# Spatial products one by one among the dense products, gate product ahead of the normalisation, first scores one product later

### What is the reference?

```python
h = x @ w_in + b_in                     # -> q | k | v | z (u, v halves) | gate_a | gate_g
y_a = SWA_GQA(q, k, v, sinks) @ w_branch_attn       # window 128, 16 heads of 64, 4 key heads
u, v = split(gelu(z)); v = layer_norm(v)
y_g = (u * (tril(w_s) @ v + b_s)) @ w_branch_gmlp   # per chunk of 128 tokens, 8 groups of 128 channels
x = layer_norm(alpha * x + (sigmoid(gate_a) * y_a + sigmoid(gate_g) * y_g) @ w_out)
x = layer_norm(alpha * x + square(relu(x @ w_up)) @ w_down)
```

### What does the change do?

One generator, `middle`, now gives the order of the part from the end of zu up to the first queries, and TensorE, ScalarE and VectorE all follow it. Spatial products stand singly behind one dense product each, the first token half ahead of the second, where before both halves of a channel group stood together; they begin before the last zu and end among the queries. They take banks 6 and 7 in turn by channel group. In each attention step VectorE does the branch ("gx") or query eviction ahead of the sum "dn_". The first scores of a group stand behind the first of the second-half queries; the row maxima of the first two units wait for the last "sb", whose buffers they use.

```diff
+def middle(g):
+    sps = [("sp", gi, th) for th in range(2) for gi in range(8)]
+    ks = [("k", c, ip) for c in range(2) for ip in K_PARTS[g]]
+    vs = [("v", b0) for b0 in V_FROM[g]]
+    qs = [("q", e, 0) for e in range(8)]
+    zus = [("zu", e, th) for e in range(8) for th in range(2)]
+    if g == 0:
+        yield from zus[:12]
+        yield ("cbias",)
+        yield zus[12]
+        for u in zus[13:] + ks + vs + qs:
+            yield u
+            if sps and u[1:] not in ((0, "h"), (1, "h")):
+                yield sps.pop(0)
+    else:
+        for i in (6, 7):
+            yield ("zv", i, 0)
+            yield ("zv", i, 1)
+            yield zus[2 * i - 8]
+            yield zus[2 * i - 7]
+        for n, u in enumerate(zus[8:] + ks + vs + qs):
+            yield u
+            if sps and n >= 3:
+                yield sps.pop(0)
...
 def pe_order(g):
-    if g == 0:
-        mid = [("sp", 0), ks[0], ("sp", 1), ks[1], ks[2], ("sp", 2), ks[3], ks[4], ("sp", 3), ks[5], ("sp", 4), vs[0], vs[1], ("sp", 5), vs[2],
-               ("sp", 6), vs[3], ("sp", 7), vs[4]]
-    else:
-        mid = [ks[0], ("sp", 3), ks[1], ("sp", 4), ks[2], ("sp", 5), ks[3], ("sp", 6), vs[0], vs[1], ("sp", 7), vs[2], vs[3]]
-    for u in mid:
-        if u[0] == "sp":
-            yield ("sp", u[1], 0)
-            yield ("sp", u[1], 1)
-        else:
-            yield u
-    for e in range(8):
-        yield ("q", e, 0)
+    yield from middle(g)
     steps, rest = att_parts()
     for t in range(NT):
-        if t < NU and t % 2 == 0:
+        if 0 < t < NU and t % 2 == 0:
             yield ("S", t)
         yield from steps[t][0]
+        if t == 0:
+            yield ("S", t)
...
 def dve_order(g):
+    for u in middle(g):
+        if u[0] == "sp":
+            yield ("sa",) + u[1:]
+            yield ("sb",) + u[1:]
+        elif u[0] == "v":
+            yield ("vx2", u[1])
+        elif u[0] == "q" and u[1:] in Q_ON_DVE:
+            yield ("qx",) + u[1:]
...
-        if 0 <= t - 2 < NU and t - 2 not in T_ON_ACT:
-            yield ("ct", t - 2)
+        yield from dense(steps[t][0])
         if 0 <= c < NU:
             yield ("dn_", c)
-        yield from dense(steps[t][0])
-        if 0 <= c < NU:
             yield ("rc", c)
             yield ("ml", c)
...
 def plan_banks(g, order, first):
-        if kind == "S" and u[1] == 0:
+        if u == ("q", 0, 1):
             ring, i = [6, 7], 0
...
-            banks[u] = 6 + u[2]
+            banks[u] = 6 + u[1] % 2
...
                         if t >= 2:
                             dve.wait_ge(*at("act", g, "ex", t - 2, sub))
+                        else:
+                            dve.wait_ge(*at("dve", g, "sb", 7, 1))
```

More of the change, by code:

```diff
@@ L75, in pe_order @@
                 yield ("zp", th, half, kp, b4)
-        for e in range(8):
[L77 to L80, removed]
-    else:
[L82 to L85, removed]
+    else:
+        for i in range(6):
+            yield ("zv", i, 0)
+            yield ("zv", i, 1)
             if i >= 4:
@@ L160, in act_order @@
         yield ("w00",)
-    zg = [("zg", blk) for blk in range(NB)]
     if g == 0:
[L163 to L166, removed]
-    else:
-        for i in range(11):
-            if i < 8:
-                yield zg[i]
+        for blk in range(NB):
+            yield ("zg", blk)
+    else:
+        for i in range(6):
+            yield ("zg", i)
             if i >= 3:
@@ L173, in act_order @@
                 yield ("zu", i - 3, 1)
-    for c in range(2):
-        for ip in K_PARTS[g]:
+    for u in middle(g):
+        if u[0] == "zu" and (g == 0 or u[1] >= 3):
+            yield u
+            if g and u[2] and u[1] < 5:
+                yield ("zg", u[1] + 3)
+        elif u[0] == "k":
+            if g and u[1:] == (0, 0):
+                yield ("vh", 0)
             for half in range(2):
                 for i in range(2):
[L178 to L189, removed]
+                    yield ("kx",) + u[1:] + (half, i)
+        elif u[0] == "v":
+            if u[1]:
+                yield ("vl", u[1])
+            yield ("vh", u[1])
+        elif u[0] == "q" and u[1:] not in Q_ON_DVE:
+            yield ("qx",) + u[1:]
     def dense(part):
@@ L257, in dve_order @@
             yield ("cb", gi)
+        yield ("sk0",)
+        yield ("sk1",)
     else:
@@ L610, in tq_ @@
         def tq_(g, gi, th):
-            return scr[:, (16 * g + 2 * gi + th) % 3, :]
+            return scr[:, (16 * g + 8 * th + gi) % 3, :]
         def ms_(g, t):
@@ L1197, in _ @@
                         dve.wait_ge(*at("dve", 0, "cb", gi))
-                        if 2 * gi + th >= 3:
-                            dve.wait_ge(*at("dve", g, "sb", (2 * gi + th - 3) // 2, (2 * gi + th - 3) % 2))
+                        no = 8 * th + gi
+                        if no >= 3:
+                            dve.wait_ge(*at("dve", g, "sb", (no - 3) % 8, (no - 3) // 8))
                         if g:
-                            i = (16 * g + 2 * gi + th) % 3
+                            i = (16 * g + no) % 3
                             n = 8 * g - 1 - (8 * g - 1 - i // 2) % 3
```

### Where does the old version spend its time?

One profiled execution on the slowest core, in us unless ns is written; L12 is line 12 of the kernel. 1 busy time (PEld: TensorE's weight loads), 2 busy tenths in 40 slices (PEclk: granted clock), 3 DMA queues, 4 the chain that ended last, 5 costly groups with the idle time before them and its releaser, 6 DMA issues.

```text
span 1024.7 us, 17116 instructions; the slowest of 8 cores (1023.2 to 1024.7 us)
## 1 busy us (share of the span) xinstructions
PE 1003.6 (98%) x5910; PEld 495.6 (48%) x5910; DVE 574.6 (56%) x1204; ACT 387.3 (38%) x621; POOL 106.6 (10%) x177
## 2 busy tenths in 40 slices
PE   8999999999999999999999999999999999999996
PEld 3446555544444444444444645555444444444443
DVE  4877667746785312344486827775486842134354
ACT  0447777731324200331133657775223430023212
POOL 4120000000110000001122000000010100010024
PEclk9999999999999999999999999999999999999998
DMA  9996244253788903953196622544277565087022
GB/s 156 181 185 113 30 72 67 43 145 71 139 144 152 149 6 46 163 80 83 62 183 115 107 42 43 84 75 86 68 136 133 83 124 82 1 126 121 1 83 82
DMA packets 20630, 98.85 MB, mean 96 GB/s; under 512 B 2369, under 2 KB 3265, under 8 KB 12098
## 3 DMA queue, kind: packets, MB, share of 16 engines
q0 software_dynamic: 13200, 73.14, 46.1%
q1 hardware_dynamic: 7346, 24.61, 7.1%
HBM read 162.50 MB, written 8.39 MB: 167 GB/s over the span
## 4 chain that ended last, share of the span: by engine, by line
PE 93%; DVE 3%; issue 2%; ACT 0%; POOL 0%; DVEq 0%; POOLq 0%; ACTq 0%
PE ps L718 62%; PE ps L936 21%; PE ps L762 3%; PE ps L848 2%; PE ps L835 1%; DVE scr L1248 1%; PE ps L739 1%; PE ps L914 1%; PE ps L879 1%; PE ps L869 1%; PE ps L870 1%; PE ps L793 1%; DVE scr L1204 1%; POOL scr L1497 0%; DVE den L1277 0%
## 5 line engine op out<-in xcount | busy, mean ns | idle before, releaser
L718 PE MATMUL ps<-reg,ring 128*128 128x512 bf16 x1536 | 344.7, 379 | 0.3 <-issue 0.3
L718 PE MATMUL ps<-xT_s,ring 128*128 128x512 bf16 x1104 | 251.2, 377 | 0.0
L718 PEld LDWEIGHTS ps<-reg,ring 128*128 128x128 bf16 x1536 | 147.5, 98 | 173.5 <-issue 2.6
L936 PE MATMUL ps<-ring,reg 128*128 128x512 bf16 x992 | 214.8, 379 | 0.0
L1078 ACT ACTIVATE scr<-ps 128x512 f32<-128x512 f32 x128 | 76.2, 597 | 255.8 <-PE ps L718 252.5
L718 PEld LDWEIGHTS ps<-xT_s,ring 128*128 128x128 bf16 x1104 | 103.2, 98 | 115.0 <-issue 2.8
L936 PEld LDWEIGHTS ps<-ring,reg 128*128 128x128 bf16 x992 | 97.1, 98 | 117.0
L1343 DVE SCALAR_TENSOR_TENSOR reg<-ps,scr 128x512 bf16<-128x512 f32 x128 | 88.3, 691 | 113.5 <-ACT scr L1078 113.5
L1426 POOL TENSOR_TENSOR lst<-lst,mhalf 128x1 f32<-128x1 f32 x48 | 45.1, 939 | 327.2 <-DVE lst L1113 226.9
L1248 DVE CUSTOM_DVE_ANT_1 scr<-ps,lnbuf 128x384 f32<-128x384 f32 x128 | 65.7, 551 | 21.6 <-PE ps L835 21.3
L1445 POOL DMA_DIRECT2D ring<-wst x62 | 34.1, 554 | 357.7 <-PE ps L718 225.3
(11 more groups left out here) (113 smaller groups left out, 853.9 us busy)
## 6 DMA issues: line engine op xcount, KB each, us to landing
ring<-wst POOLq DMA_DIRECT2D x62, 1024.0 KB, 11.1
regK<-x SPq DMA_DIRECT2D x16, 512.0 KB, 6.0
y<-scr SPq DMA_DIRECT2D x15, 512.0 KB, 2.6
lnbuf<-lnrep SPq DMA_DIRECT2D x4, 1024.0 KB, 10.1
xT_s<-xt POOLq DMA_DIRECT2D x2, 1024.0 KB, 21.5
ring<-wz POOLq DMA_DIRECT2D x2, 1024.0 KB, 10.5
ring<-wz POOLq DMA_DIRECT2D x7, 256.0 KB, 17.4
xT_s<-xt POOLq DMA_DIRECT2D x7, 256.0 KB, 15.9
```

What stands on the lines that cost most here:

```text
L718: r = eng.matmul(out, lhsT=lhs(k), rhs=rhs(k), start=(k == 0), stop=(k == 7))
L936: r = eng.matmul(ps[:, b + half, :], lhsT=hreg[fi // 8][:, th, fi % 8, bb * 128:(bb + 1) * 128], rhs=wd(g, fh * 4 + qt)[:, fi % 4, half * ...
```

### How long did it take before?

| what | value |
|---|---|
| median of 3 runs | 1026.22 us (1026.04 to 1219.76) |
| profiled execution, its own time | 1026.22 us |
| span of its slowest core (all: 1023.2 to 1024.7 us) | 1024.7 us |
| TensorE (PE) busy | 1003.6 us, 98% of the span |
| VectorE (DVE), ScalarE (ACT) busy | 574.6 us, 387.3 us |
| chain that ended last: share of PE, of VectorE | 93%, 3% |
| VectorE, first and second operation of a spatial product (L1204, L1214), x32 each | 745 ns, 684 ns |
| VectorE, values (L1221, two blocks), branch (L1298), row maxima of half a unit (L1248) | 686 ns, 688 ns, 551 ns |
| eight dense query products from 90.92 us on TensorE | 13.98 us |

### Faster or slower?

The edit cost 0.91% of the run time.

The changed kernel takes 1035.24 us (median of 4 runs, 1034.83 to 1129.89) against 1026.13 us for the kernel before beside it; the ratio is 1.0091, with a 95% interval of 1.0071 to 1.0111. It is 9.1 us slower. In the longest run of either kernel (1129.89 and 1219.76 us) the cores of one die had a lower clock, and ratios here leave such runs out.

The account below looks back on a forecast made before the run. TensorE, busy 98% of the span, sets the end, so only gaps can be won. Gains of 2, 1 and 2 + 1 us sum to 6 us: 1026.2 - 6 = 1020.2, predicted 1020.8 us, range 1017.8 to 1024.8 us.

Parts of the forecast that it names:

- the waits of TensorE in the old profile: TensorE's waits on row maxima, normalisation, spatial evictions and a query eviction: 8.2 us, 0.8% of the span, the gaps within reach.
- three parts of the change: Spatial products one by one, 2 us won; later first scores, 1 us; gate product first, 2 and 1 us.
- some gap elsewhere: Allowance for a gap turning up at an unnamed place, moving the forecast from 1020.2 to 1020.8 us.
- The strongest way to the other side: All 32 spatial products wait singly for banks, 0.45 us each: 14 us against 4 us won, near 1036 us; no own chance.
- VectorE keeps pace: Single spatial products: VectorE needs 1.43 us each against TensorE's 1.95 us, except beside value evictions, which the second bank absorbs.
- The gate product ahead of the normalisation: Attention steps: normalisation and next maxima come about 0.6 us sooner, winning 2 of 3.1 us and 1 of 2.5 us.
- the single spatial products with their banks: Spatial products between dense ones: stalled pairs held TensorE 1.34 us instead of 0.45 us; 2 us won by spacing them.
- the later first scores: Second group's first scores: a query product of 1.73 us covers their 1.0 us wait for a query eviction; 1 us won.

### Why was the prediction wrong?

**The main cause.** The change also moved the two small operations on the attention sinks ahead of the first spatial eviction on VectorE. They wait for a transfer of 4 KB that lands at about 81.5 us. VectorE takes its list in order and stood from 65.7 to 81.6 us, both spatial banks stayed full, and TensorE waited 13.6 us for one of them; the matmuls behind the wait ran at 1.2 instead of 2.4 GHz at first, which cost about 2 us more. With these two operations put back and the rest of the change kept, the kernel took 1019.58 us instead of 1035.24 us; with their order kept and the transfer issued at 2.8 us instead of 38.2 us it took 1019.61 us; with them moved ahead in the kernel before, and nothing else, it took 1041.78 us instead of 1026.13 us.

**The step that failed** was the list of what the change can move. The prediction took the waits of TensorE in the old profile (8.2 us) as all that was at stake, counted three parts of the change on them, and gave 0.6 us to "some gap elsewhere". That gap was 13.6 us, with about 2 us at half clock behind it. It came from a fourth part, the moved sinks' operations, which was not in the sum. They are short (0.17 and 0.16 us) and had waited for nothing, so neither busy times nor waits of before pointed at them. What they cost was not their length but the landing of their transfer, and the profile of the kernel before had it: issued at 39.4 us, 42.3 us to landing, first reader at 94.2 us. Their new place is behind the bias operations, which end at 65.7 us in that same profile; a reader moved to 65.7 us stands for about 16 us.

**The strongest way to the other side** came near the time by luck: it had the right place and the wrong reason. It let each of the 32 spatial products wait singly for its bank, 14 us in all, near 1036 us, and the time came out at 1035.24 us. But there was one wait of 13.6 us, not 32 small ones, and with the sinks' operations put back no spatial product waited at all. VectorE keeps pace, as the prediction had it, though at 1.54 us per product where it lags (82.04 to 83.58 us) and not the 1.43 us of its two operations; TensorE takes 1.95 us.

**Half clock was not in the sum.** TensorE stood from about 69.3 to 82.9 us, and the two key products behind that took 3.95 us where a pair of the same shapes takes 2.17 us afterwards: 1.8 us more, and about 0.2 us on the spatial product ahead of them. The granted clock by stretch in the changed kernel (us, then busy time of TensorE, its weight loads, VectorE, ScalarE and GpSimd, then the clock, DMA share and GB/s):

```profile
65.00:70.00 5.00, 4.32 (x26) 2.02 (x24) 0.72 (x3) 1.96 (x3) 0.13 (x1) 1.00 1.09 187
70.00:75.00 5.00, 0.00 (x0) 0.00 (x0) 0.00 (x0) 0.10 (x1) 0.40 (x1) 0.83 0.98 165
75.00:80.00 5.00, 0.00 (x0) 0.00 (x0) 0.00 (x0) 0.00 (x0) 0.00 (x0) 0.50 1.02 174
80.00:85.00 5.00, 2.06 (x14) 1.56 (x15) 2.94 (x6) 0.50 (x2) 0.00 (x0) 0.50 1.03 173
85.00:90.00 5.00, 5.00 (x32) 2.61 (x31) 3.13 (x6) 3.34 (x7) 0.00 (x0) 0.81 0.42 80
```

The clock fell from 2.4 to 1.2 GHz while TensorE had nothing to do, stayed there when the matmuls began again, and came back between 85 and 90 us. The Trainium skill, page "TensorE: Matmul & The Clock Gate", section "Part 1: The HAM clock gate", says that the slow clock is the resting state and that activity releases it; the rows agree, 0.50 while TensorE stands and into its first matmuls, 1.00 under load.

**What was right.** Without the fourth part the change won about the 6 us that were forecast: the kernel took 1019.58 us, 6.5 us less than the 1026.13 us before, and near the predicted 1020.8 us. The gate product ahead of the normalisation is worth 3.4 us of it (1022.96 us without it, 1019.58 us with it), forecast at 3 us: scores waited 0.7 instead of 3.1 us for the row maxima, and value products 0.8 instead of 2.5 us.

**What agreed only as a sum.** All the rest of the change together, the single spatial products with their banks, the later first scores and the new order around them, is worth the other 3.2 us, forecast at 3 us. These were not run apart, and the trace speaks against one of the two terms. The later first scores were to win 1 us. Their wait of 1.0 us went, but two waits of 0.9 us came: a branch product waits for the eviction of a gate on ScalarE, which stands behind exponentials that wait for the row maxima of those first scores. The prediction priced what stands ahead of the scores and not what follows them. By these waits this part lost 0.8 us, and the single spatial products won about 4 us instead of 2 us; that split is an estimate from the waits, not measured.

**The balance.** 13.6 us of wait and about 2 us at half clock, less the 6.5 us that the rest of the change wins, make 9.1 us; measured are 1035.24 - 1026.13 = 9.1 us.

### What carries over to other kernels?

When a change moves an operation forward on an engine that works in order, look up when each of its inputs arrives, the transfers above all: issue time plus time to landing, against the operation's new start. An operation that never waited in the old profile may have been covered by its late place, and the busy times show nothing of this. Where it must stay forward, issue its transfer early; the Trainium skill, page "DMA: Bandwidth & Descriptors", section "Rules for kernel authors", advises to issue a transfer early and wait for it late, and here either half alone removed the wait (1019.61 and 1019.58 us).

### What did the runs show of the hardware?

A transfer of 4 KB took 43.3 us to land when it was issued at 38.15 us, and 11.3 us when it was issued at 2.8 us. The late one was issued late because SyncE, which issues it, waited for matmuls (L754) ahead of it, 32.4 us in two waits; moved ahead of these waits it went out at 2.8 us. While it was under way the DMA engines were full: from 35 to 85 us the share was 0.97 to 1.09 in every stretch of 5 us, and from 30 to 85 us 8.30 of 10.04 MB went over GpSimd's queue, with weights of 1 MB each. The waits of SyncE in the changed kernel (us in total, times, longest):

```profile
SPq L497 <- PE ps L754: 32.4, 2, 27.6
```

The Trainium skill, page "DMA: Bandwidth & Descriptors", section "Issuing engines are not separate DMA queues", says that transfers run on the same 16 DMA engines and interleave, whoever issued them; the 43.3 us fit this, but how much of it is the weights and how much the transfers ahead on the sinks' own queue was not measured apart: the early issue escaped both.
